# Hybrid encoder trunk on one core: the first feed-forward stage takes the seven-product scheme of the second, and both fronts interleave two pairs

### What is the reference?

```python
def conv_ffn(h, w_up, conv_w, conv_b, w_down):
    u = h @ w_up                                   # 1024x1024 by 1024x5632
    u = causal_depthwise_conv(u, conv_w, width=3) + conv_b
    ug, uv = u[..., :D_FF], u[..., D_FF:]
    return (jax.nn.silu(ug) * uv) @ w_down         # 2816 by 1024
...
for i in range(DEPTH):                             # DEPTH = 2
    mod = (c_act @ ada_w[i] + ada_b[i])[:, None, :]
    sh_m, sc_m, g_m, sh_f, sc_f, g_f = jnp.split(mod, 6, axis=-1)
    ...                                            # h = h + g_m * mixer_i(...)
    hn = rms_norm(h, norm_ffn[i]) * (1 + sc_f) + sh_f
    h = h + g_f * conv_ffn(hn, f_w_up[i], f_conv_w[i], f_conv_b[i], f_w_down[i])
return rms_norm(h, norm_final)
```

### What was edited?

`ffn_stage` as it was is dropped, and what was `ffn_seven` serves both layers under its name. In layer 0 it also carries the modulation of layer 1, by half widths (512 columns), in a place in the operand area; the gate's part comes at the end in full width. In both layers the front changes: the products of pairs 0 and 1 interleave, and the last twelve sums of the input move from GpSimd to VectorE; `x_low` uses another VectorE operation where there is no shift. Semaphores are renamed and shared, and `w_mu`, a tile of the mixers, is freed during the stage and allocated again after it.

```diff
-def ffn_stage(k, a, layer):        # the version by four blocks, with pe_up, dve_up, dve_mod, pe_mod ...
-    if layer:
-        return ffn_seven(k, a, layer)
...
-def ffn_seven(k, a, layer):
+def ffn_stage(k, a, layer):
...
-    first = (Unit(0, 0, 0, 0, 0), Unit(0, 7, 7, 1, 1, 1))
+    first = (Unit(0, 0, 0, 0, 0, places=(0, 1, 2, 3, 7, 8, 9)), Unit(0, 0, 0, 1, 1, 1, places=(4, 5, 6, 10, 11, 12, 13)))
...
+    def load_rows(sp, i, q, free):
+        sp.wait_ge(*free)
+        if q == 0:
+            sp.wait_ge(k.nm["lo"], l0 + 28)
+        for kt in range(KT):
+            if kt >= 2:
+                sp.wait_ge(m_acc, i * 16 + (8 * q + kt - 1))
+            sp.dma_start(ada_w[:, kt % 2, :], a.ada_w[1, kt * P:(kt + 1) * P, span(i * D + q * HALF, HALF)]
+                         ).then_inc(m_landed[kt % 2], 16)
+
+    def step_sp(sp, units, size0=7, rows=None):
+        for unit, size, load in zip(units, (size0, 7, 4), (load_up, load_down, load_up)):
             raw_used(sp, unit, size)
             load(sp, unit)
+            if layer == 0 and unit is units[0]:
+                load_rows(sp, *rows)
+
+    def rows_free(i, q):
+        return (done, i * 44 + (DONE0 + 14 + 22 * q - 7))
...
-    def x_sums(pool, m):           # M1, M6, M7: four GpSimd sums each, between the lows of pair 0
...
+    def mod_ps(pe, i, q, joins):
+        pe.wait_ge(m_acc, i * 16 + (8 * q + KT))
+        pe.wait_ge(joined, joins - 3)
+        for m in range(4):
+            last = pe.matmul(k.ps[2][:, HALF + m:HALF + m + 1], ada_acc[:, m * P:(m + 1) * P], k.ones[:, 0:1], start=True, stop=True)
+        last.then_inc(m_ps, 1)
...
             product(pe, unit, p, between)
+            if layer == 0 and mod and p == M3:
+                mod_ps(pe, *mod, joins)
...
-        up_pe(pe, first[0], None, lambda n: head_pe(pe, n))
-        up_pe(pe, first[1])
+        up_pe(pe, first[0], None, head, (M3, M5, M4, M2))
+        up_pe(pe, first[1], products=(M3, M5, M4))
+        up_pe(pe, first[0], None, head, (M1, M6, M7))
+        up_pe(pe, first[1], products=(M2, M1, M6, M7))
...
-            dve.tensor_tensor(x_lo[m][:, j, :], x_from(m, j), x_hi[m][:, j, :].bitcast(F32), ALU.subtract
-                              ).then_inc(k.nm["lo"], 1)
+            dve.scalar_tensor_tensor(out=x_lo[m][:, j, :], in0=x_from(m, j), scalar=k.ones[:, 0:1],
+                                     in1=x_hi[m][:, j, :].bitcast(F32), op0=ALU.mult, op1=ALU.subtract).then_inc(k.nm["lo"], 1)
...
+    def row_dve(dve, i, q, kt):
+        dve.wait_ge(m_landed[kt % 2], i * 128 + (64 * q + 16 * (kt // 2) + 16))
+        ...                        # one operation of 128x512: ada_acc += row * cact
-    def up_dve(dve, unit, prev=None):
+    def up_dve(dve, unit, prev=None, mod=None, rows=None):
...
+        before = {0: (0, 1), 1: (2, 3), 2: (4, 5), 4: (6, 7)}
+        for n in range(6):
+            if layer == 0 and rows:
+                for kt in before.get(n, ()):
+                    row_dve(dve, *rows, kt)
             join(dve, unit, n)
...
-        join(dve, first[0], 0)
-        for j in range(4):
-            x_low(dve, M1, j)
-        join(dve, first[0], 1)
-        for m in (M6, M7):
-            for j in range(4):
-                x_low(dve, m, j)
-        for n in range(2, 6):
+        made = [(m, j) for m in (M1, M6, M7) for j in range(4)]
+        added(dve, *made[0])
+        for n, (m, j) in enumerate(made):
+            if n + 1 < len(made):
+                added(dve, *made[n + 1])
+            x_low(dve, m, j)
+        for n in range(6):
             join(dve, first[0], n)
```

More of the change, by code:

```diff
@@ L1105, in done, with made, used @@
+    def made(self, t):
+        return self.at(self.places[t] + 1)
     def done(self, x):
         return self.i * 44 + (self.d + x)
+    def used(self, t):
+        return self.done(self.places[t] + 1)
     def free(self, t):
-        return self.done((-4 if t < 2 else 0) if self.after_down and t < 4 else t - 3)
+        return self.done((-4 if t < 2 else 0) if self.after_down and t < 4 else self.places[t] - 3)
     def pair(self, x=0):
@@ L1135, in last_units @@
     return (Unit(i, k, d, n, j), Unit(i, k + 7, d + 7, n + 1, j + 1, 1), Unit(i, k + 14, d + 14, n + 2, j - 2))
-def ffn_seven(k, a, layer):
-    nc, f, front = k.nc, k.ffn, k.front
+def ffn_stage(k, a, layer):
+    nc, front = k.nc, k.front
+    if layer == 0:
+        k.ffn = {n: k.sem("ffn_" + n) for n in
+                 ("zero", "done", "u_lin", "tap", "silu", "gated", "g_hi", "g_free", "resid", "last", "raw0", "raw1",
+                  "joined", "taken", "w_sum", "w_hi", "w_lo")}
+        for n in ("row0_or_stored", "row1_or_copied", "acc_or_y", "mod_ps_or_t", "mod_or_copied"):
+            k.ffn[n] = k.sem("ffn_" + n)
+    f = k.ffn
     with ExitStack() as st:
@@ L1155, in ffn_seven @@
         with ExitStack() as inner:
+            room = lambda name, shape: inner.enter_context(nc.sbuf_tensor(f"{name}_{layer}", shape, F32))
+            room("above_acc", [P, 2, S])
+            ada_acc = room("ada_acc", [P, S])
+            room("above_rows", [P, 2, S])
+            ada_w = room("ada_w", [P, 2, HALF])
+        with ExitStack() as inner:
             t = inner.enter_context(nc.sbuf_tensor(f"x_t_{layer}", [P, 16, HALF], F32))
@@ L1161, in ffn_seven @@
         sb = lambda name, shape, dt=F32: st.enter_context(nc.sbuf_tensor(f"{name}_{layer}", shape, dt))
-        y = sb("y", [P, KT, S])
+        if layer:
+            y = sb("y", [P, KT, S])
+        else:
+            sb("below", [P, KT // 2, P])
         last_raw = sb("last_raw", [P, 2, S])
         last_hi, last_lo = sb("last_hi", [P, 2, S], F32R), sb("last_lo", [P, 2, S], F32R)
-        row = [sb(f"out_row{i}", [P, D]) for i in range(TT)]
+        if layer:
+            row = [sb(f"out_row{i}", [P, D]) for i in range(TT)]
+        else:
+            gate_w, gate_acc = [sb(f"gate_w{i}", [P, D]) for i in range(2)], sb("gate_acc", [P, D])
     raw = [k.w_room, k.sq_room]
-    raw_landed = [f["rows0_or_raw0"], f["rows1_or_raw1"]]
-    joined, x_sum, w_sum, w_hi_done, w_lo_done, done = (
-        f[n] for n in ("rows2_or_joined", "rows3_or_xsum", "acc_or_wsum", "mod_ps_or_whi", "mod_or_wlo", "u_copy_or_done"))
-    LAND0, JOIN0, XSUM0, SUM0, HI0, LO0, DONE0, COPY0 = 192, 192, 192, 48, 6, 6, 2 * FT + 4, 8
-    taken = k.nm["scale_or_taken"]
+    raw_landed = [f["raw0"], f["raw1"]]
+    joined, taken, w_sum, w_hi_done, w_lo_done, done = (f[n] for n in ("joined", "taken", "w_sum", "w_hi", "w_lo", "done"))
+    m_landed, m_acc, m_ps, m_done = [f["row0_or_stored"], f["row1_or_copied"]], f["acc_or_y"], f["mod_ps_or_t"], f["mod_or_copied"]
+    LAND0, JOIN0, COPY0, SUM0, HI0, LO0, DONE0 = (n * layer for n in (512, 132, 88, 110, 198, 194, 234))
     tiles0, outs0 = FT * layer, (KT * PARTS + KT) * layer
@@ L1232, in sp_part, with gate_sp @@
             for q in range(2):
-                step_sp(sp, step_units(i, q))
-        step_sp(sp, step_units(4, 0))
-        for unit, load in zip(last_units(4, 1), (load_up, load_up, load_down)):
+                step_sp(sp, step_units(i, q), 7 if q else 4, (i, q, rows_free(i, q)))
+        step_sp(sp, step_units(4, 0), 7, (4, 0, rows_free(4, 0)))
+        for n, (unit, load) in enumerate(zip(last_units(4, 1), (load_up, load_up, load_down))):
             raw_used(sp, unit, 7)
             load(sp, unit)
+            if layer == 0 and n == 0:
+                load_rows(sp, 4, 1, rows_free(4, 1))
+    def gate_sp(sp):
+        sp.wait_ge(done, DONE0 + 226)
+        for kt in range(KT):
+            if kt >= 2:
+                sp.wait_ge(m_acc, 80 + kt - 1)
+            sp.dma_start(gate_w[kt % 2][:, :], a.ada_w[1, kt * P:(kt + 1) * P, 5 * D:6 * D]).then_inc(m_landed[kt % 2], 16)
     def sums_begin(pool, unit):
@@ L1273, in down_pool @@
             low(pool, unit, t, True)
-    def x_sums(pool, m):
-        for j in range(4):
-            if m == M1:
-                pool.wait_ge(k.nm["lo"], l0 + 4 * M5 + j + 1)
-                pool.wait_ge(k.nm["t"], t0 + t_at[("s", 8 + j)])
-                out, x0, x1, op = fresh[0][:, j, :], t[:, j, :], t[:, 8 + j, :], ALU.add
-            elif m == M6:
-                pool.wait_ge(k.nm["t"], t0 + t_at[("a", M2, j)])
-                out, x0, x1, op = t[:, 12 + j, :], t[:, 12 + j, :], t[:, j, :], ALU.subtract
-            else:
-                out, x0, x1, op = t[:, 4 + j, :], t[:, 4 + j, :], t[:, 8 + j, :], ALU.subtract
-            pool.tensor_tensor(out, x0, x1, op).then_inc(x_sum, 1)
-    def first_pool(pool):
-        unit = first[0]
-        sums_begin(pool, unit)
-        low(pool, unit, M3)
-        low(pool, unit, M5)
-        sum_rest(pool, unit, 0)
-        sum_rest(pool, unit, 1)
-        low(pool, unit, M4)
-        sum_rest(pool, unit, 2)
-        low(pool, unit, M2)
-        x_sums(pool, M1)
-        low(pool, unit, M1)
-        x_sums(pool, M6)
-        low(pool, unit, M6)
-        x_sums(pool, M7)
-        low(pool, unit, M7)
```

(197 more changed lines are left out.)

434 lines of the change are left out of this document (57 added, 377 removed).

### What does the profiler show before the change?

How to read it: one execution, slowest core, us unless ns; L and a number is a source line. 1 busy time by engine, 2 the same in 40 slices (tenths; PEclk the granted TensorE clock), 3 DMA queues, 4 the chain that set the end, 5 groups by cost and what they waited for, 6 DMA issues and landing times.

```text
span 3164.1 us, 62389 instructions
## 1 busy us (share of the span) xinstructions
PE 2942.0 (93%) x25588; PEld 2329.9 (74%) x25588; DVE 1814.6 (57%) x2550; ACT 1239.3 (39%) x1991; POOL 1525.4 (48%) x1228
## 2 busy tenths in 40 slices
PE   5989899999999999998999969999889799999998
PEld 5734466777777878776778858888877588888887
DVE  4578787676544354448233045655644966566567
ACT  2267787322111111125442045555431443443445
POOL 1101000235666565565446435546454876776772
PEclk6889999999999999999999989999999899999999
DMA  5400000532222222221342222112121121121111
GB/s 197 131 16 8 8 1 2 193 100 73 86 80 73 73 74 73 70 83 52 135 151 85 89 82 84 58 51 74 42 90 40 40 67 40 53 63 43 53 54 67
DMA packets 207615, 225.89 MB, mean 71 GB/s; under 512 B 15246, under 2 KB 172513, under 8 KB 207393
## 3 DMA queue, kind: packets, MB, share of 16 engines
q1 hardware_dynamic: 195088, 180.41, 18.3%
q10 hardware_dynamic: 12305, 42.25, 3.7%
HBM read 185.15 MB, written 37.22 MB: 70 GB/s over the span
## 4 chain that ended last, share of the span: by engine, by line
PE 53%; POOL 13%; issue 12%; DVE 7%; ACT 2%; DMA 2%; POOLq 0%; SPq 0%; DVEq 0%; ACTq 0%
PE ps L148 12%; PE ps L150 11%; PE ps L149 11%; POOL w_hi L158 6%; POOL w_lo L160 5%; PE ps L3690 2%; PE ps L3702 2%; PE ps L2292 1%; PE ps L2281 1%; DMA w_room<-in_f_w_up_dram 1%; PE ps L2303 1%; PE ps L3615 1%; PE ps L3739 1%; PE ps L3729 1%; POOL w_lo L1258 1%
## 5 line engine op out<-in xcount | busy, mean ns | idle before, releaser
L158 POOL TENSOR_TENSOR w_hi<-w_room,ones 128x128 fp32r<-128x128 f32 (+1 forms) x288 | 262.8, 912 | 739.2 <-PE ps L150 641.8
L160 POOL TENSOR_TENSOR w_lo<-w_room,w_hi 128x128 fp32r<-128x128 f32 (+1 forms) x288 | 312.1, 1084 | 22.5
L979 DVE SCALAR_TENSOR_TENSOR uc<-u,pc,uc 128x1024 f32<-128x1024 f32 x88 | 133.6, 1519 | 301.9 <-ACT uc L963 295.8
L148 PE MATMUL ps<-hn_hi,w_hi 128*128 128x512 f32 x704 | 279.9, 398 | 18.1 <-POOL w_lo L160 17.1
L149 PE MATMUL ps<-hn_lo,w_hi 128*128 128x512 f32 x704 | 278.0, 395 | 0.0
L150 PE MATMUL ps<-hn_hi,w_lo 128*128 128x512 f32 x704 | 277.6, 394 | 0.0
L148 PE MATMUL ps<-x_hi,w_hi 128*128 128x512 f32 x616 | 246.4, 400 | 24.2 <-DVE x_lo L1528 14.9
L148 PE MATMUL ps<-g_hi,w_hi 128*128 128x512 f32 x640 | 251.8, 393 | 5.0 <-POOL w_lo L160 4.6
L150 PE MATMUL ps<-g_hi,w_lo 128*128 128x512 f32 x640 | 249.4, 390 | 0.0
L149 PE MATMUL ps<-g_lo,w_hi 128*128 128x512 f32 x640 | 249.2, 389 | 0.0
L149 PE MATMUL ps<-x_lo,w_hi 128*128 128x512 f32 x616 | 243.2, 395 | 0.0
(11 more groups left out here) (431 smaller groups left out, 7417.4 us busy)
## 6 DMA issues: line engine op xcount, KB each, us to landing
w_room<-in_f_w_up_dram SPq DMA_DIRECT2D x68, 512.0 KB, 3.9
f_ada_w<-in_ada_w_dram SPq DMA_DIRECT2D x48, 512.0 KB, 3.9
rwkv_scratch<-rp_stage ACTq DMA_DIRECT2D x48, 512.0 KB, 3.1
rc_raw<-rwkv_scratch SPq DMA_DIRECT2D x32, 512.0 KB, 3.9
d_r<-in_ada_w_dram ACTq DMA_DIRECT2D x24, 512.0 KB, 6.0
w_room<-in_f_w_down_dram SPq DMA_DIRECT2D x80, 128.0 KB, 2.2
sq_room<-in_f_w_up_dram SPq DMA_DIRECT2D x20, 512.0 KB, 4.7
ada_w<-in_ada_w_dram SPq DMA_DIRECT2D x16, 512.0 KB, 8.5
```

The source lines that it names most:

```text
L148: pe.matmul(out, w_hi, x_hi, start=first, stop=False, skip_group_check=skip)
L158: pool.tensor_tensor(hi, raw, one, ALU.mult).then_inc(k.w_hi_done, 1)
L160: pool.tensor_tensor(k.w_lo[s][:, tiles, :], raw, hi.bitcast(F32), ALU.subtract).then_inc(k.w_split if n else k.w_half, 1)
L979: dve.scalar_tensor_tensor(out=c[wi][:, :], in0=u[wi][:, tap:tap + S], scalar=k.pc[:, bass.ds(i * (2 * FF_TILES) + col, 1)], in1=c[wi][:, ...
```

### What were the times without the change?

| | us |
|---|---|
| time, median of 3 runs | 3165.21 (3162.34 to 3165.6) |
| profiled execution: its own time | 3165.97 |
| profiled execution: span of the core | 3164.1 |
| PE busy in the span | 2942.0 (93%) |
| DVE busy | 1814.6 (57%) |
| POOL busy | 1525.4 (48%) |
| ACT busy | 1239.3 (39%) |

### What was expected?

The prediction took TensorE to bound both FFN stages. Its terms, 3165 - 75 + 5 - 24, gave 3071 us; it said 3075 us, as some front gain may only move a wait, range 3056 to 3100.

### Did it help?

Faster: a run takes 1.2% less time than it did.

The changed kernel takes 3122.36 us (median of 4 runs, 3118.19 to 3128.99) against 3163.78 us before (4 runs): a ratio of 0.9876, interval 0.9861 to 0.9891. It is 41 us faster, where 90 were forecast.

A forecast was written before the change was run, and what follows sets the result against it.

The forecast's parts named there:

- the two fronts, counted as 24 us of gain: Start of both layers' FFN stages: interleaved products and twelve sums moved to VectorE, about 12 us less in each layer.
- the sum of 3071 us: Whole kernel: 3165 - 75 + 5 - 24 = 3071 us; 3075 was given, as some front gain may only move a wait.
- layer 0's is 75 us shorter when it is made as layer 1's: Layer 0's FFN stage: 753.4 us would fall to layer 1's 678.2, the whole difference of 75 us.
- The 264 matmuls fewer: Layer 0's FFN stage: 84 matmuls instead of 96 per pair, over 22 pairs, save 60 us.
- waits for split weights: Layer 0's FFN loop: the other 15 us of the difference, which layer 1's loop does not show.
- layer 1's stage plus 5 us is the new layer 0 stage: Layer 0's new FFN stage: layer 1's stage plus the modulation, with 5 us added.
- the 5 us for the modulation: Layer 0's FFN stage: 5 us for TensorE's sums waiting for the eighth row and for the gate rows at the end.
- its strongest way to be slower: Layer 0's loop: late row chain stalls TensorE each step; at 11 us a step about 3185 us; slower given 0.04.
- a row operation costs 0.7 us: VectorE in layer 0's stage: eight 128x512 row operations per step, about 0.7 us each, 56 us in ten steps.
- the work hides in VectorE's idle time: Layer 0's stage: nearly all 56 us of row operations hidden between joins, VectorE being busy only 458 of 678 us.
- interleaving gives 12 us a front: Both fronts: TensorE gets pair 1's products while VectorE makes operands, GpSimd loses twelve sums; about 12 us less per layer.

### Why was the prediction wrong: the modulation cost seven times its price, and interleaving did not shorten the fronts?

The main cause, by its number: with the making of the modulation (layer 1's, inside layer 0's stage) left out and all else as in the changed kernel, the kernel took 3086.8 us instead of 3122.4. The modulation costs 35.6 us, of which the prediction counted 5. Layer 0's stage and the wait behind it, read in one trace each, say 35.1. The second cause is the two fronts, counted as 24 us of gain and worth about 3 (1.1 us in layer 1; in layer 0 about 1.8, its stage without the modulation against layer 1's before). The two account for the miss: the sum of 3071 us, with 30.6 and 21 us put back, is about 3122 us.

**That TensorE bounds the stage, and that layer 0's is 75 us shorter when it is made as layer 1's: the size was right, one term in it misread.** With the modulation left out layer 0's stage took 675.8 us, where it took 753.4 before and layer 1's took 677.6. The 264 matmuls fewer at 0.226 us are 60 us. The other 15 us were put down to waits for split weights, by the two loops alone. Over the whole stages TensorE waited as long in layer 1's, 24.2 us, as in layer 0's, 22.6 us, since layer 1's front has waits of its own (the kernel before, layer 0's stage and then layer 1's):

```profile
PE ps L148 <- POOL w_lo L160: 21.7, 31, 4.7
PE ps L148 <- DVE hn_lo L649: 0.9, 2, 0.6
...
PE ps L148 <- DVE x_lo L1528: 14.9, 13, 3.9
PE ps L148 <- POOL w_lo L1258: 9.3, 6, 3.5
```

About 9 of the 15 us are the small matmuls of the old modulation sum, at the price found below; the rest is not told apart.

**That layer 1's stage plus 5 us is the new layer 0 stage: the step that failed.** The term that failed is the 5 us for the modulation: it measured 35.6. Four things were missed in it, 31.0 us in the stage and 4 behind it.
- The sum's own matmuls. Layer 1's stage, taken as the base, has none. The eight records of one-column matmuls in a step displace four products: 20 us of the loop hold 86 products with them and 90 without, 0.9 us, or 9 us in ten steps. The kernel before had such matmuls too, but they lay inside its 753.4 us, and taking over the whole difference of 75 us struck them out.
- Waits of TensorE for the eighth row, 13.0 us: 5.3 in the first step and 2.7, 2.5 and 2.5 in three steps at the loop's head. The mechanism is the one the prediction named as its strongest way to be slower, only smaller, in four steps of ten. In the three at the loop's head the rows' first load is issued behind two loads of weights, so that the first row is there 7.5 us after VectorE is free for it. With two rows issued ahead of the weights the loop's waits for rows fell from 7.7 to 1.1 us, the stage from 706.8 to 696.8 us, and the kernel took 3114.1 us. The first step's wait stayed; what makes it, and how much of any of these waits comes from row operations being slower than counted, was not tested apart.
- The clock behind them. The stage has 41.0 us at a granted clock of 1.2 GHz, and 27.3 us without the modulation. The 13.7 us more, at half the rate, lose 6.9 us; 10.2 of the 41.0 us lie in the loop, behind the three waits there.
- The gate rows at the end: TensorE waits 4.1 us for them behind the stage.

9, 13.0 and 6.9 us are 28.9 of the 31.0 us in the stage; the rest is not told apart.

**That a row operation costs 0.7 us: wrong.** The 80 took 100.5 us and not 56 (70 at a mean of 1353 ns). The price was read from the join, the VectorE operation that adds a product to a buffer, which takes its second operand from PSUM. Of the 70, the six that ran with no GpSimd instruction beside them took 0.75 us each, the other 64 took 1.41 us on the mean. The join kept its 682 ns beside the same GpSimd. The Trainium skill, on the page "SBUF — State Buffer", section "SBUF: two separate sides", says that a VectorE instruction with two SBUF inputs contends with a GpSimd instruction that reads SBUF, for the whole of an instruction. The trace agrees: two SBUF inputs 1353 ns, one SBUF and one PSUM input 682 ns.

**That the work hides in VectorE's idle time: half right.** It has the time, since the stage's VectorE is busy 552 of 707 us. But the rows stand in one chain with a load ahead of each pair, and that chain has a deadline on TensorE. A late chain also delays what is behind it: with the sum placed one product later the loop's waits for rows vanished, 8.7 us of other waits stood in the loop where there had been 9.1 in all, and the stage came down by 5.3 us, about what the clock gave back (the kernel took 3118.2 us).

**That interleaving gives 12 us a front: wrong.** Layer 1's stage, where only the front differs, went from 677.6 to 676.5 us. TensorE's waits in the front were 22.7 us for `x_lo` (the low parts of the input) and weights before, and are 22.5 us after, for other things:

```profile
PE ps L148 <- DVE x_lo L1205: 11.9, 11, 3.7
PE ps L148 <- ACT u L1217: 5.0, 1, 5.0
PE ps L148 <- DVE x_lo L1208: 4.2, 3, 2.4
PE ps L148 <- DVE u L1228: 1.4, 1, 1.4
```

(The view is that of TensorE's waits after the change, 2399 to 2540 us.) The work that interleaving brings forward on TensorE was never the limit: VectorE is, busy for 50.0 of the 50.5 us in which it makes layer 1's operands after, and for 52.3 of 54 us before:

```profile
2399.50:2450.00 50.50, 34.68 (x118) 24.04 (x119) 50.01 (x58) 21.74 (x35) 28.36 (x17) 0.82 0.15 42
```

(Window, its length, busy time of TensorE, its weight loads, VectorE, ScalarE and GpSimd, granted clock.) With the last twelve sums narrowed to 16 columns VectorE had 7 us less to do and each front was 6 us shorter; the kernel took 3108.8 us. And pair 1's products, now done early, meet a new wait. Its second-last product needs a PSUM bank that ScalarE must first copy into `u`, and pair 0 holds `u` until its taps (the convolution, four operations of VectorE) are through. VectorE and then ScalarE in layer 1's front after (start us, us it took):

```profile
2453.99 3.87 DVE L1228 TENSOR_TENSOR u<-u,ps 128x512 f32<-128x512 f32 x6
2458.58 7.04 DVE L1240 SCALAR_TENSOR_TENSOR uc<-u,pc,uc 128x1024 f32<-128x1024 f32 x4 [0.71 <-ACT uc L1390]
...
2465.65 1.06 ACT L1395 ACTIVATE uc<-uc 128x1024 f32<-128x1024 f32 x1 [4.15 <-DVE uc L1240]
2466.61 0.58 ACT L1217 ACTIVATE u<-ps 128x512 f32<-128x512 f32 x1
```

All six joins of pair 0 now stand behind the last operand, then its taps, and only then does ScalarE take pair 1's first half into `u`; TensorE stands for 5.0 us until 2467.24 us. What did help is the move of the twelve sums to VectorE: with them back on GpSimd and the rest as in the changed kernel, layer 1's stage took 680.4 us, 3.9 more, and the kernel 3136.8 us, although VectorE then had twelve sums of 0.68 us less to do. So interleaving, with the new operation for the lows, by itself made layer 1's stage 2.8 us longer (677.6 to 680.4), and the move made it 3.9 us shorter.

### What carries over to other kernels?

When a stage's twin is taken as the price of a new stage, list what the twin does not carry (here the small matmuls of a side job) and price it apart, from the engine that bounds the stage. A side job in an idle engine is free only if its whole chain, loads included, ends before the bound engine asks for the result: count that chain against its deadline in each kind of step, and look where in the issuing queue its first load stands. Giving the bound engine more to do while operands are made helps only if the engine that makes them is not itself full, and it moves the wait to the next buffer that the two pieces of work share.

### What was not expected of the hardware?

A wait of 2.5 us on TensorE in a loop that otherwise ran without a gap cost about 1.7 us again, as a stretch of 3.4 us at 1.2 GHz behind it: three such waits, 10.2 us at the lower clock, and none where the waits were gone or broken into pieces of at most 1.5 us. In the loop of layer 0's stage before, each of four waits of 2.1 us was followed by 3.4 us at 1.2 GHz as well. The changed kernel with the wait of 2.7 us at 888.6 us, granted clock 0.91 over the 20 us:

```profile
880.00:900.00 20.00, 17.28 (x74) 13.97 (x73) 16.70 (x15) 6.28 (x9) 15.58 (x10) 0.91 0.33 110
```

And VectorE's operation on two SBUF operands took 1.41 us on the mean beside GpSimd and 0.75 us alone, while an equally wide one with a PSUM operand stayed at 682 ns. What GpSimd adds did not depend on the width: of the last twelve sums of two SBUF operands in layer 1's front, 512 columns wide, five were held up and took 1.77 us and the others 0.68 us; cut to 16 columns, six took 1.26 us and the others 0.16 us: 1.1 us more in both. So making such an operation narrower saves its own time and not the time that it is held up.
